# Gate biases and three norm rows spread by TensorE from one small load, in a hybrid decoder block on eight cores

**Profiler page.** The page is one execution under the profiler, slowest core; times in us unless marked ns, Lnnn a source line. Parts: engine busy times, 40 slices in busy tenths (PEclk is TensorE's granted clock), DMA queues, the critical chain, the costliest instruction groups (busy, mean ns, idle before and its releaser), DMA issues.

```text
span 607.1 us, 8864 instructions; the slowest of 8 cores (604.5 to 607.1 us)
## 1 busy us (share of the span) xinstructions
PE 590.3 (97%) x3428; PEld 507.7 (84%) x3428; DVE 503.6 (83%) x795; ACT 344.3 (57%) x433; POOL 32.3 (5%) x61
## 2 busy tenths in 40 slices
PE   8998999999999999999999999999988999999996
PEld 6998889889989889889889887888767987888884
DVE  4855996976995995967949999999999869999994
ACT  6748544425443524325324347969686578877784
POOL 2220200100000100100100000000000000000000
PEclk9998999999999999999999999999999999999999
DMA  8921632613821612514316389999999949999950
GB/s 247 316 80 62 184 105 95 185 36 109 240 69 70 188 57 74 171 35 130 116 36 181 115 288 284 287 348 360 334 334 304 296 139 318 330 342 313 337 185 35
DMA packets 33420, 117.42 MB, mean 193 GB/s; under 512 B 4625, under 2 KB 4785, under 8 KB 33362
## 3 DMA queue, kind: packets, MB, share of 16 engines
q1 hardware_dynamic: 31104, 112.74, 57.9%
q0 software_dynamic: 2128, 3.96, 2.3%
q10 hardware_dynamic: 146, 0.16, 0.1%
HBM read 116.16 MB, written 0.66 MB: 192 GB/s over the span
## 4 chain that ended last, share of the span: by engine, by line
PE 90%; DVE 7%; ACT 2%; issue 1%; POOL 0%; DVEq 0%; ACTq 0%; POOLq 0%
PE ps L368 30%; PE ps L401 27%; PE ps L385 10%; PE ps L382 6%; PE ps L460 6%; PE ps L701 4%; DVE w_lo L346 3%; PE ps L686 2%; PE ps L625 1%; PE ps L584 1%; ACT w_hi L339 1%; PE ps L590 1%; PE ps L688 1%; PE ps L734 1%; PE ps L690 0%
## 5 line engine op out<-in xcount | busy, mean ns | idle before, releaser
L339 ACT ACTIVATE w_hi<-w_raw 128x1024 fp32r<-128x1024 f32 (+1 forms) x113 | 117.6, 1052 | 37.0 <-PE ps L385 22.4
L346 DVE TENSOR_TENSOR w_lo<-w_raw,w_hi 128x1024 fp32r<-128x1024 f32 x110 | 132.0, 1218 | 3.4 <-ACT w_hi L339 3.0
L385 PE MATMUL ps<-h_b,w_hi 128*128 128x256 f32 (+2 forms) x384 | 92.7, 319 | 0.0
L368 PE MATMUL ps<-h_a,w_hi 128*128 128x512 f32 (+1 forms) x288 | 83.1, 374 | 1.3 <-DVE h_a L470 1.3
L368 PE MATMUL ps<-h_b,w_hi 128*128 128x512 f32 (+1 forms) x288 | 82.0, 370 | 0.0
L382 PE MATMUL ps<-h_b,w_lo 128*128 128x128 f32 (+2 forms) x384 | 65.6, 253 | 0.0
L382 PEld LDWEIGHTS ps<-h_b,w_lo 128*128 128x128 f32 x384 | 61.7, 191 | 0.0
L368 PEld LDWEIGHTS ps<-h_b,w_hi 128*128 128x128 f32 x288 | 51.7, 188 | 10.2
L368 PEld LDWEIGHTS ps<-h_a,w_hi 128*128 128x128 f32 x288 | 50.8, 188 | 10.6 <-DVE h_a L470 1.4
L385 PEld LDWEIGHTS ps<-h_b,w_hi 128*128 128x128 f32 x384 | 59.6, 194 | 0.0
L401 PE MATMUL ps<-w_hi,n_t 128*128 128x512 f32 x176 | 57.7, 399 | 0.0
(11 more groups left out here) (233 smaller groups left out, 1144.5 us busy)
## 6 DMA issues: line engine op xcount, KB each, us to landing
w_raw<-wt SPq DMA_DIRECT2D x113, 512.0 KB, 5.7
raw_mid<-wt SPq DMA_DIRECT2D x36, 512.0 KB, 11.2
raw_more<-wt SPq DMA_DIRECT2D x28, 512.0 KB, 12.9
raw_early<-wt SPq DMA_DIRECT2D x13, 512.0 KB, 9.1
xin<-x SPq DMA_DIRECT2D x8, 512.0 KB, 12.8
raw_late<-wt SPq DMA_DIRECT2D x7, 512.0 KB, 10.3
raw_last<-wt SPq DMA_DIRECT2D x6, 512.0 KB, 10.7
row<-rows POOLq DMA_DIRECT2D x5, 512.0 KB, 8.6
```

The costliest lines, as they stand in the source:

```text
L339: act.activation(hi, source, ACT.Copy).then_inc(w_hi_done, 1)
L346: eng.tensor_tensor(lo, source, hi.bitcast(F32), ALU.subtract).then_inc(w_lo_p if by_pool(n) else w_lo_v, 1)
L368: last = pe.matmul(o, w[a][:, kd * P:(kd + 1) * P], moving(i, kd, b), start=(kd == 0 and a == b), stop=(kd == KD - 1 and a == LO))
L385: last = pe.matmul(both, w[HI][:, block], moving(kd), start=(kd == 0), stop=(kd == KD - 1))
```

**Old kernel.**

| what | value |
|---|---|
| median of 3 runs | 609.86 us (609.49 to 610.34) |
| the profiled execution's own time | 608.91 us |
| its span on the slowest core | 607.1 us |
| TensorE busy | 590.3 us (97%) |
| VectorE busy | 503.6 us (83%) |
| ScalarE busy | 344.3 us (57%) |
| DMA | 117.42 MB, mean 193 GB/s |
| chain that ended last | TensorE 90%, VectorE 7%, ScalarE 2%, issue 1% |
| VectorE busy from 390 to 405 us | 15.00 of 15 us |

**Task.**

```python
z = norm(x, mix_norm) @ w_in          # holds g_a, g_b, g_c
ga, gb, gc = split(sigmoid(concat(g_a, g_b, g_c) + b_gate), 3)
merged = ga * y_a + gb * y_b + gc * y_c
x = x + merged @ w_o
x = x + cross_attention(norm(x, xattn_norm), norm(mem, mem_norm))
x = x + swiglu(norm(x, ffn_norm))
return norm(x, final_norm)
```

**Modification.** The rows of gains and biases are loaded once, as four copies of all eight rows on partitions 0 to 31 and a fifth on partitions 32 to 39. ScalarE rounds the 40 partitions, and VectorE replaces the fifth copy by its remainder. A matmul with a stationary that picks row r and row 32 + r then gives the row on all 128 partitions in PSUM. For the gate biases it accumulates into the gate's own product, and ScalarE takes the sigmoid straight from PSUM, right after each product. For the memory, cross-attention and FFN norm rows it goes to a free PSUM tile, from which ScalarE copies it. The last norm row is still broadcast by a DMA, at a later place.

```diff
+        def row_copies(pe, r, ps, add):
+            for i, o in enumerate(halves(ps)):
+                last = pe.matmul(o, row_pick[0:ROW_PARTS, r:r + 1].to_broadcast([ROW_PARTS, P]),
+                                 rows_r[0:ROW_PARTS, i * HALF:(i + 1) * HALF], start=not add, stop=not add)
+            return last
 # GpSimd
-            pool.wait_ge(v_trans, PAIRS)
-            load_row(R_GATE_B)
-            pool.wait_ge(g_added, 1)
-            load_row(R_GATE_C)
...
-            load_row(R_OUT, row_2, row_2_in)
+            pool.wait_ge(t_done, 2 * PAIRS - 2)
+            pool.dma_start(prob[0:ROW_PARTS, 0, :], rows.unsqueeze(0).to_broadcast([ROW_PARTS // N_ROWS, N_ROWS, D]))\
+                .then_inc(rows_loaded, 16)
+            pool.wait_ge(ff_prod, 2)
+            pool.dma_start(row_2, rows[R_OUT:R_OUT + 1, :].to_broadcast([P, D])).then_inc(rows_loaded, 16)
 # TensorE
+            def bias(r, ps):
+                return lambda k: row_copies(pe, r, ps, True) if k == KD - 1 else None
...
             def ready_ga(k):
                 if k == 0:
-                    pe.wait_ge(g_added, 1)
+                    pe.wait_ge(g_sig, 1)
+                if k == KD - 1:
+                    row_copies(pe, R_GATE_A, psum[0], True)
...
-                    own_gemm(pe, T_GC, KD, psum[1], own)
+                    own_gemm(pe, T_GC, KD, psum[1], own, bias(R_GATE_C, psum[1]))
...
-                    own_gemm(pe, T_GB, KD, psum[0], own)
+                    own_gemm(pe, T_GB, KD, psum[0], own, bias_gb)
...
             def ready_a(k):
...
+                if k == 4:
+                    pe.wait_ge(root_done, 1)
+                    row_copies(pe, R_MEM, psum[3], False).then_inc(row_ps, 1)
...
+            def between_oc(n):
+                if n == T_OC + 2:
+                    pe.wait_ge(row_out, 1)
+                    row_copies(pe, R_X, psum[3], False).then_inc(row_ps, 1)
+                if n == T_OC + KD - 2:
+                    merged_transposes(0)
+
+            pe.wait_ge(g_sig, 3)
+            keep_warm(14, psum[0][:, 0:P])
             pe.wait_ge(z_lo, 1)
...
+            row_copies(pe, R_FF, psum[3], False).then_inc(row_ps, 1)
             memory_values(1)
             memory_values(2)
+            pe.wait_ge(row_out, 3)
 # ScalarE
-            def gate_sigmoid(g, count):
-                act.wait_ge(g_added, count)
-                act.activation(gate[g][:, :], gate[g][:, :], ACT.Sigmoid).then_inc(g_sig, 1)
+            def gate_sigmoid(g, ps, n):
+                act.wait_ge(gemm_done, n)
+                act.activation(gate[g][:, :], ps[:, :], ACT.Sigmoid).then_inc(g_sig, 1)
+
+            def row_copy(dst, count):
+                act.wait_ge(row_ps, count)
+                act.activation(dst, psum[3][:, :], ACT.Copy).then_inc(row_out, 1)
...
-                    load_table(ACT.Sqrt)
+                    load_table(ACT.Sigmoid)
+                    gate_sigmoid(0, psum[0], T_GB + KD)
                     splits.before(T_GC + KD - 1)
...
                     rounded(act, y_t[:, :, HI, :], a_y[:, :, :], y_hi)
+                    gate_sigmoid(1, psum[1], T_GC + KD)
...
                     act.activation(u_sq[:, :, :], u_acc[:, :, :], ACT.Square).then_inc(sq_ready, 1)
+                    gate_sigmoid(2, psum[0], T_GA + KD)
...
                 if e + 2 == PAIRS:
+                    act.wait_ge(rows_loaded, 16)
+                    act.wait_ge(conv_done, KD)
+                    act.wait_ge(y_ready, KD)
+                    rounded(act, rows_r[0:ROW_PARTS, :], prob[0:ROW_PARTS, 0, :], const_r)
                     splits.before(T_GC - 1)
...
             splits.before(T_OB + 3)
+            load_table(ACT.Sqrt, 3)
             act.wait_ge(var_ps, 1)
...
             splits.before(T_OB + 4)
             load_table(ACT.Sigmoid)
-            gate_sigmoid(0, 1)
-            splits.before(T_OB + 6)
-            gate_sigmoid(2, 3)
-            splits.before(T_OA)
-            gate_sigmoid(1, 2)
             splits.before(T_OA + 2)
...
             rounded(act, z_t[:, :, HI, :], u_acc[:, :, :], z_hi)
+            row_copy(row[:, :], 1)
             splits.before(T_OC + 3)
...
             splits.before(T_OC + 4)
+            act.wait_ge(z_lo, 1)
+            row_copy(row_2, 2)
             merged_hi(0)
...
             load_table(ACT.Sqrt)
+            row_copy(row[:, :], 3)
             splits.before(T_XV + 2)
 # VectorE
-            def gate_add(g, ps, loads, n):
-                v.wait_ge(gemm_done, n)
-                v.wait_ge(row_in, 16 * loads)
-                v.tensor_tensor(gate[g][:, :], ps[:, :], row[:, :], ALU.add).then_inc(g_added, 1)
...
-                    gate_add(0, psum[0], 1, T_GB + KD)
...
-                    gate_add(1, psum[1], 2, T_GC + KD)
...
-                    gate_add(2, psum[0], 3, T_GA + KD)
...
                 if e + 2 == PAIRS:
+                    low = slice(LOW_ROWS, ROW_PARTS)
+                    v.wait_ge(const_r, 3)
+                    remainder(v, rows_r[low, :], prob[low, 0, :], rows_r[low, :], rows_lo)
                     splits.before(T_GC - 1)
...
-            v.wait_ge(row_in, 16 * 4)
+            v.wait_ge(row_out, 1)
             norm_scale(v, B_MEM, mem_in[:, 0, :], mem_in[:, 0, :], row[:, :])
```

More of the change, by code:

```diff
@@ L108 @@
 R_MIX, R_GATE_B, R_GATE_C, R_GATE_A, R_MEM, R_X, R_FF, R_OUT = range(8)
+N_ROWS = 8
+LOW_ROWS = 32
+ROW_PARTS = LOW_ROWS + N_ROWS
 RAW, SPLIT = 5, 6
@@ L177, in build @@
         stat = sb("stat", [P, 3, N_BLOCKS])
-        out_stat = sb("out_stat", [P, 3])
+        out_stat = sb("out_stat", [P, 4])
         xstat = sb("xstat", [P, 5, XH])
@@ L183, in build @@
         o_t = sb("o_t", [P, KD, 2, P], R32)
+        with ExitStack() as s10:
+            rows_r = sb("rows_r", [P, D], R32, scope=s10)
         c_sig = sb("c_sig", [P, NC_TOK])
         u_pad = sb("u_pad", [P, 2, NC_TOK])
-        u_acc = sb("u_acc", [P, KD, P])
         u_odd = sb("u_odd", [P, P])
@@ L191, in build @@
         a_acc = sb("a_acc", [P, P])
+        u_acc = sb("u_acc", [P, KD, P])
+        row_pick = sb("row_pick", [P, N_ROWS], R32)
         a_y = sb("a_y", [P, KD, P])
@@ L262, in build @@
         psum = [ctx.enter_context(nc.psum_tensor(f"ps{i}", [P, 2 * HALF], F32)) for i in range(4)]
-        const_done, const_r, par_in, pad_in, gain_in, row_in, row_2_in, mem_in_done, res_in = sems(
-            "const_done", "const_r", "par_in", "pad_in", "gain_in", "row_in", "row_2_in", "mem_in_done", "res_in")
+        const_done, const_r, par_in, pad_in, gain_in, rows_loaded, mem_in_done, res_in = sems(
+            "const_done", "const_r", "par_in", "pad_in", "gain_in", "rows_loaded", "mem_in_done", "res_in")
+        rows_lo, row_ps, row_out = sems("rows_lo", "row_ps", "row_out")
         w_loaded = [sem(f"w_loaded{s}") for s in range(RAW_SLOTS)]
@@ L285, in build @@
         zs_ready, zl_ready, z_ready, z_hi, z_lo = sems("zs_ready", "zl_ready", "z_ready", "z_hi", "z_lo")
-        g_added, g_sig, m_part, m_done, m_trans, m_hi, m_lo = sems(
-            "g_added", "g_sig", "m_part", "m_done", "m_trans", "m_hi", "m_lo")
+        g_sig, m_part, m_done, m_trans, m_hi, m_lo = sems(
+            "g_sig", "m_part", "m_done", "m_trans", "m_hi", "m_lo")
         ac_ready, au_summed, au_ready, a_step, ab_ready, y_ready, y_hi, y_lo = sems(
@@ L523, in _ @@
             splits.before(T_F - AHEAD)
-            def load_row(r, dst=row[:, :], done=row_in):
-                pool.dma_start(dst, rows[r:r + 1, :].to_broadcast([P, D])).then_inc(done, 16)
             pool.wait_ge(n_ready, TB)
@@ L735, in column_sums, with bias_gb @@
                 last.then_inc(done, 1)
+            def bias(r, ps):
+                return lambda k: row_copies(pe, r, ps, True) if k == KD - 1 else None
+            def bias_gb(k):
+                if k == KD - 1:
+                    pe.wait_ge(rows_lo, 1)
+                    pe.wait_ge(const_done, 7)
+                    row_copies(pe, R_GATE_B, psum[0], True)
             def ready_ga(k):
                 if k == 0:
-                    pe.wait_ge(g_added, 1)
+                    pe.wait_ge(g_sig, 1)
+                if k == KD - 1:
+                    row_copies(pe, R_GATE_A, psum[0], True)
                 if k == 4:
@@ L775, in _ @@
                     pe.wait_ge(k_lo, PAIRS)
-                    own_gemm(pe, T_GB, KD, psum[0], own)
+                    own_gemm(pe, T_GB, KD, psum[0], own, bias_gb)
             def memory_transposes(b):
                 pe.wait_ge(n_ready, B_MEM + b + 1)
-                pe.wait_ge(*((root_done, 1) if b == 0 else (n_lo, B_MEM + 1)))
+                pe.wait_ge(*((row_out, 2) if b == 0 else (n_lo, B_MEM + 1)))
                 transposes(pe, psum[3], mem_in[:, b, :], KD).then_inc(n_trans, 1)
@@ L785, in ready_b @@
                 if k == 0:
-                    pe.wait_ge(g_added, 2)
+                    pe.wait_ge(g_sig, 2)
                 if k == 3:
@@ L800, in merged_transposes @@
                 pe.wait_ge(m_done, 3 + i)
```

(29 more changed lines are left out.)

**Forecast.** TensorE was taken to bind up to about 409 us, then mostly VectorE to about 468 us; 1.4 + 0.5 + 0.8 - 0.9 + 1.0 + 0.5 = +3.3 us, trimmed for slack to 612.7 us, between 610.2 and 614.8.

**Outcome.** New time over old: 1.0036, so close to no change.

| | before | after |
|---|---|---|
| median of 10 runs | 609.69 us | 611.67 us |
| ratio, 95% interval | 1 | 1.0036 (1.0026 to 1.0046) |
| span of the slowest core | 607.1 us | 609.4 us |

The change makes the kernel slower by 2.0 us. First the page of the changed kernel: engines, DMA, and the chain by line.

A forecast was written before the change was run, and what follows sets the result against it.

The forecast's parts named there:

- VectorE's three additions (3.6 us) and the removed loads are worth nothing: Before 405 us: three row additions of 1.21 us leave VectorE and six broadcasts leave the DMA, all counted as nothing.
- The rival in which VectorE enters its own stretch ahead: 3.6 us fewer additions and early sigmoids let VectorE start its stretch ahead, outrunning the new work: 608 us; chance of faster 0.10.
- Six gate-bias matmuls cost 6 x 0.234 = 1.4 us: Gates, in TensorE's own stretch up to about 409 us: six added matmuls of 0.234 us each, +1.4 us.
- The memory norm row and the cross-attention norm row fall where TensorE has slack: The added matmuls of the memory and first norm rows fall where TensorE has slack; no cost counted.
- The kernel is bound by VectorE from about 409 us on: From about 409 to about 468 us the chain of waits runs mostly over VectorE, with ScalarE handing it rounded weights.
- The layer norm's root comes 0.8 us later: ScalarE: a further table load of 1.28 us plus 0.20 us dummy, against 0.67 us idle before, delays VectorE's chain: +0.8.
- The sigmoids gone give 0.9 us back: Sigmoids leave the stretch from 413 us, so the rounded weight VectorE waited 0.94 us for is there in time: -0.9.
- the first row copy takes 1.0: ScalarE's first row copy, about 1.05 us, stands right ahead of the chain's rounding at 427.61 us: +1.0.
- The FFN norm row costs 0.5 us on TensorE and 0.5 on ScalarE: Its matmuls lack TensorE slack, +0.5; its copy, the third, holds the cross attention's transposes and value roundings, estimated +0.5.

**Why the prediction was right in direction and size, and by which errors.**

The kernel was forecast 3 us slower (612.7 us, 610.2 to 614.8) and is 2.0 us slower (611.67 us, ratio 1.0036, 1.0026 to 1.0046). The time is in the range, but by luck: the added work cost more than was forecast, and a gain that the forecast did not have made up for it.

The main cause of the measured slowdown is TensorE's added work in the gates' stretch, where TensorE never waits. With the six matmuls that add the gate biases left out the kernel took 1.0001 times the old time (0.9989 to 1.0013), and the stretch from the first gate product to the layer norm's root went from 52.45 to 49.91 us.

Point by point:

- *VectorE's three additions (3.6 us) and the removed loads are worth nothing, as TensorE waits for neither.* This held. VectorE is 1.5 us less busy over the span, and no stretch in which TensorE runs without a wait got shorter by it. The rival in which VectorE enters its own stretch ahead failed: it had caught up with ScalarE's roundings there anyway, and waited 0.67 us for the root.
- *Six gate-bias matmuls cost 6 x 0.234 = 1.4 us.* The step failed in size: they cost 2.54 us, 0.85 for a pair. These matmuls have 40 rows where their neighbours have 128, and at each change the weight load stands idle for 0.37 us. With the same matmuls on 128 partitions (zeros in the picking tile) the pair took 0.47 us, as predicted per matmul, the gate stretch shrank by 1.16 us, and the kernel took 1.0002 times the old time (0.9992 to 1.0012). The Trainium skill, TensorEngine Tiling (Array Packing), Key Properties, says that changing the tiling mode drains the engine. The two idle times of 0.37 us ahead of the weight loads, and none with 128 rows, fit that, but no trace here shows in which mode a matmul of 40 rows runs. The trace of before already has such gaps of 0.37 and 0.35 us at the score matmuls, which have 64 rows.
- *The memory norm row and the cross-attention norm row fall where TensorE has slack.* Nearly: they used the slack up. In the changed kernel both pairs stand in the chain that ended last (0.65 and 0.66 us); the stretch from z_t to the first memory block grew by 0.28 us, and not at all with 128 rows.
- *The kernel is bound by VectorE from about 409 us on.* This was a misreading. The chain of the kernel before stays on TensorE up to 427.21 us and changes to ScalarE and VectorE only there (`409.18 18.03 PE ps L401 x78`). From 409 to 427 us TensorE was busy for 18.00 of 18 us and VectorE for 16.96. No term of the sum fell with it, as the remainder z_t, for which T_OC waits, comes out of VectorE's and ScalarE's work.
- *The layer norm's root comes 0.8 us later, for a further load of ScalarE's function table.* The step held, with 0.67 us of VectorE's wait, but is worth less: with the load moved into ScalarE's idle time the stretch fell by 0.54 us.
- *The sigmoids gone give 0.9 us back, the first row copy takes 1.0.* Up to z_t it held: the stretch from the root to z_t is 19.98 us before and 19.99 after, and 19.07 with ScalarE's copy of the memory norm row moved ahead of its wait for the branch input, out of the way of the weight rounding. Behind z_t it did not: in that kernel TensorE's filler matmuls (which multiply nothing of use) end last there, and the next stretch grew by 0.62 us, so that the copy is worth 0.3 us of the kernel's time.
- *The FFN norm row costs 0.5 us on TensorE and 0.5 on ScalarE.* The sum held, 0.91 us in its stretch; with that row loaded by DMA again the stretch was 7.87 us, as before. The split did not: a pair of 0.85 on TensorE explains nearly all, and with the pair at 0.47 us ScalarE's copy alone kept the stretch at 8.78 us.
- *What was missing.* The change puts 32 bytes of `row_pick` below the tiles `h_a` and `h_b`, which so begin at a multiple of 64 bytes instead of 32 past one. The key and value products, which stream them, got faster: 48 matmuls of 512 columns in 11.05 us instead of 11.25, 0.37 us for each pair of heads, 2.6 us up to the gates and 0.2 in the memory keys. The kernel before with nothing but a spare 32-byte tile there ran at 0.9951 (0.9937 to 0.9964), 3.0 us faster, and the changed kernel with 32 bytes more at 1.0085 (1.0065 to 1.0105), 5.2 us slower than the old. The change puts new tiles into the memory plan; that they move everything behind them was not considered.

So the work as written costs about 5 us (3.3 forecast), and an accident of placement pays about 3 of it back. Within a core, from the first scores to the end, the work is 4.1 us with the tiles at a multiple of 64 and 5.0 us at 32 past one, and the placement 2.5 to 3.4 us. The stretches named here (3.2 + 0.3 + 0.9 = 4.4 us) cover the first; what the second has more is not traced to a cause. The term of the forecast that was off most is the gate biases, 2.54 us in place of 1.4. Why the start of the operand matters to TensorE, and for which steps other than 32 bytes, stays open.

**What to carry to other kernels.**

Before a difference of half a per cent is put down to an edit, compare the durations of groups that the edit doesn't touch: if they moved, look at where their operands lie, and separate placement from work with a spare tile in both kernels. A small matmul put between large ones is worth trying with their row count, padded with zeros: here each pair of 40 rows paid 0.38 us for the change of shape. Work moved off an engine that has caught up gave nothing here, while the gates' matmuls, added to the engine that never waits, arrived in full.

**What the runs showed of the hardware.**

- Matmuls of 512 float32r columns from a tile that begins 32 bytes past a multiple of 64 took 0.234 us each (11.25 us for 48), from a multiple of 64 0.230 us (11.05). Three placements of `h_b` were run, at 144544, 144576 and 144608 bytes: 0.234, 0.230 and 0.234 us. For 256 columns from `mem_t`, moved in the same way, it was 5.60 us for 48 before and 5.44 after. It did not hold for every stream: the query and branch products, which stream only the last 128 to 160 columns of each part of `h_b`, were as long as before (158.3 us of busy time, and 158.8 after), and so was the product of probabilities and values, whose operand moved as well (2.87 and 2.86 us for 24).
- A pair of 40-row matmuls among 128-row ones cost 0.85 us, one of 128 rows 0.47 us, though both stream the same 2 x 512 columns.
- A stationary of one column repeated 128 times by a zero step cost nothing extra (0.47 us for the pair on 128 rows, as for two matmuls of 0.234).
